# Peer layer: the third tile's gates scattered into the table, 64 lead blocks instead of 56, fused transposes in one group

## The chip, the cores and the metric

The kernel runs as one program on one core of a Trainium2 chip. TensorE (PE) multiplies matrices into PSUM, VectorE (DVE) and ScalarE (ACT) work element by element, GpSimd (POOL) issues the indirect DMAs, and SyncE (SP) issues most of the others. The metric is the device time of the program in microseconds. Before the change the median of three runs is 1563.1 us (1562.98 to 1564.54).

## The reference, cut to what matters

The layer takes 512 tokens of width 1024. Its first half (attention, mLSTM, output projection) is not touched except that it now also writes zeros. Its second half is a product-key mixture of 16,384 experts:

```python
def block(ht):                                  # 64 tokens at a time in the reference
    q = (ht @ w_q).reshape(T, PEER_HEADS, 2, PEER_HALF)
    s1 = jnp.einsum('thd,hkd->thk', q[:, :, 0], keys1)
    s2 = jnp.einsum('thd,hkd->thk', q[:, :, 1], keys2)
    v1, i1 = lax.top_k(s1, 16); v2, i2 = lax.top_k(s2, 16)
    cand = (v1[..., :, None] + v2[..., None, :]).reshape(T, 8, 256)
    cidx = (i1[..., :, None] * 128 + i2[..., None, :]).reshape(T, 8, 256)
    top, pos = lax.top_k(cand, 16)
    eidx = jnp.take_along_axis(cidx, pos, axis=-1)
    gate = jax.nn.softmax(top, axis=-1)
    act = gelu(jnp.einsum('thkd,td->thk', u[eidx], ht)) * gate
    return jnp.einsum('thk,thkd->td', act, v[eidx])
```

So each token picks 8 x 16 = 128 experts; for each, a row of `u` is dotted with the token, and a row of `v` is added with that weight.

## The kernel before, in words

The tokens are split. The first 192 (tile 0 and the first half of tile 1) fetch the rows they chose: 384 indirect DMAs of 128 rows of 4 KB (192 from `u`, 192 from `v`), one DVE instruction for each. The other 320 tokens (`TD`) are computed densely: all 16,384 experts, in 128 blocks (`NBLK`) of 128, each block a load of 512 KB from `u` and one of 512 KB from `v`.

Of a `u` block PE makes eight transposes into PSUM, ACT copies them rounded to the fast matmul format (`hi_slots`, the high part), and the rest (`lo_slots`, the low part) comes in one of two ways. Either DVE subtracts the high part, or PE adds the high part times minus one onto the transposes (`lead_less`: two matmuls of 512 columns) and ACT copies the sum. Then PE makes 16 score matmuls with the high part and 8 with the low part, 320 columns each, and ACT takes the GELU. Of a `v` block ACT makes the high part, DVE the low part, and PE 16 value matmuls of 512 columns, whose left side is the activation times the gate.

The gates of the 320 dense tokens lie in a table in DRAM (`gate_table`, 21 MB). It is made in steps of four tokens: DVE writes two one-hot matrices for each token (`hot_rows`, from the expert's two 7-bit halves), PE multiplies them (`gates`), ACT copies the result to SBUF, and SP stores 20 tokens at a time. There are 80 such steps for 320 tokens. The table is read back as 16 loads of 1.31 MB (`load_g`), one for eight blocks.

Three stretches follow one another:

- The **lead** (56 turns, `LEAD`): scores of blocks 0 to 55, their GELUs stored to DRAM; beside them DVE's top-16 selection of the four tiles in the order 0, 1, 2, 3 (each ready by turn `SEL_AT`), the 80 gate steps, and 34 row instructions. `LOW_BY_DVE` says whose low part DVE makes: 26 of the 56.
- The **fused** stretch (72 turns): the scores of block n and the values of an earlier block in each turn, and 282 row instructions, about 3.9 a turn. The transposes come in two groups of four, each with its own copy on ACT and its own subtraction of 512 columns on DVE.
- The **tail** (58 turns): values only; GELUs are loaded back, and the last 68 row instructions are made.

The order on each engine is fixed when the program is built. In the lead a clock kept in Python (`DVE_BEHIND`, `PE_BLOCK`, `PE_STEP`) decides between which selection instructions of DVE a turn's other work stands. `rows_by_turn` spreads the row instructions. The POOL queue issues row DMAs in their order, six ahead (`RG`); a slot comes free when DVE has used the row. SP issues the loads of `u`, `v`, gates and GELUs from rings of four (`RING`) and two.

## Time and profile before

| | |
|---|---|
| median of three runs | 1563.1 us |
| span of the profiled execution | 1563.7 us |
| first and second half of the layer up to the peer stage | 0 to about 393 us |
| lead, 56 turns | 393 to 741 us |
| fused stretch, 72 turns | 741 to 1326 us |
| tail, 58 turns | 1326 to 1548 us |
| end | 1548 to 1563.7 us |
| PE busy | 97% |
| DVE busy | 90% |
| DMA moved | 455.7 MB |

The profiled execution lies 0.6 us above the median. How to read the rows further down: a row of a timeline gives the start of an instruction (or of several alike), how long it took, the engine, the line, what it writes and reads, and in brackets the idle time before it and what ended it. Matmuls overlap, so what a group of matmuls costs is the distance from its start to the start of the next group, not its duration. A window's row gives, for a stretch, its length, the busy time of each engine with the number of instructions, the granted PE clock as a share of full speed, the DMA engines' mean busy share, and the GB/s they moved.

### The profile page before, as it was taken

Reading aid. Unit: us, or ns where it says so; the run is one execution under the profiler, and the core shown is the slowest. Engines: PE = TensorE matmul, PEld = TensorE weight load, DVE = VectorE, ACT = ScalarE, POOL = GpSimd, SP = SyncE. Lnnn points to the kernel's source line nnn. Section 1 sums busy time; section 2 is a strip of 40 time slices with the busy share of each in tenths; the row PEclk is TensorE's granted clock in tenths of the full one; section 3 lists DMA queues with packets and bytes.
Section 4 is the critical chain, followed back from the end, with each engine's and each line's share of the span. In section 5 each row is a group of like instructions: output and inputs, shape, how many; then the busy total and the mean of one; then the engine's idle time right before and its main releaser. Section 6 shows DMA issues by size and latency. Waiting matters only on the chain.

```text
span 1563.7 us, 23267 instructions
## 1 busy us (share of the span) xinstructions
PE 1512.8 (97%) x8404; PEld 1281.7 (82%) x8404; DVE 1401.7 (90%) x2988; ACT 596.5 (38%) x968; POOL 493.3 (32%) x422
## 2 busy tenths in 40 slices
PE   7999999899999999999999999999999999999996
PEld 5455654788899999999898999999999899787885
DVE  5887987799999999995999999999999999989997
ACT  3104431521555445543333333333333333334343
POOL 1000000232010411010555565555555555343330
PEclk9999999999999999999999999999999999999998
DMA  9864232230465788789999999999999999999993
GB/s 325 287 217 148 101 138 59 81 98 38 136 212 154 261 262 256 251 278 313 408 396 396 402 401 410 407 397 398 399 407 404 385 402 375 362 406 377 398 391 121
DMA packets 180570, 455.71 MB, mean 291 GB/s; under 512 B 15020, under 2 KB 81700, under 8 KB 178280
## 3 DMA queue, kind: packets, MB, share of 16 engines
q1 hardware_dynamic: 113600, 231.84, 41.2%
q0 software_dynamic: 57632, 209.78, 34.9%
q10 hardware_dynamic: 9224, 12.62, 2.4%
q8 instruction: 67, 1.10, 0.3%
q14 instruction: 47, 0.39, 0.1%
HBM read 421.63 MB, written 32.25 MB: 290 GB/s over the span
## 4 chain that ended last, share of the span: by engine, by line
PE 55%; DVE 13%; DMA 4%; issue 2%; ACT 1%; DVEq 0%; SPq 0%; POOL 0%; ACTq 0%; POOLq 0%
PE peer_psum L1656 13%; PE peer_psum L1660 7%; PE peer_psum L1716 6%; PE peer_psum L1723 6%; PE peer_psum L1731 6%; PE peer_psum L1668 4%; PE peer_psum L1703 3%; PE peer_psum L1720 3%; PE peer_psum L1726 3%; DVE s_all L1807 2%; DMA s_all<-in_peer_v 2%; PE peer_psum L1641 1%; DVE s_all L1902 1%; DVE s_in L1906 1%; DVE s_all L1904 1%
## 5 line engine op out<-in xcount | busy, mean ns | idle before, releaser
L1656 PE MATMUL peer_psum<-hH,hi_slots 128*128 128x320 f32 x1024 | 307.3, 314 | 5.1 <-ACT hi_slots L1599 2.1
L1656 PE MATMUL peer_psum<-hL,hi_slots 128*128 128x320 f32 x1024 | 302.0, 309 | 0.0
L1527 POOL DMA_INDIRECT hT<-in_peer_u,eidx x128 | 146.6, 1145 | 292.0 <-DVE dots L1798 251.5
L1563 ACT ACTIVATE hi_slots<-s_all 128x1024 fp32r<-128x1024 f32 x128 | 135.9, 1062 | 189.2 <-PE peer_psum L1731 172.0
L1527 POOL DMA_INDIRECT hT<-in_peer_v,eidx x128 | 149.6, 1169 | 177.6 <-DVE s_all L1807 164.7
L1656 PEld LDWEIGHTS peer_psum<-hH,hi_slots 128*128 128x128 f32 x1024 | 192.6, 188 | 9.7 <-issue 5.2
L1656 PEld LDWEIGHTS peer_psum<-hL,hi_slots 128*128 128x128 f32 x1024 | 192.6, 188 | 3.1 <-issue 0.2
L1660 PE MATMUL peer_psum<-hH,lo_slots 128*128 128x320 f32 x1024 | 171.2, 309 | 2.1 <-DVE lo_slots L1845 2.1
L1935 DVE TENSOR_TENSOR lo_slots<-s_all,hi_slots 128x1024 fp32r<-128x1024 f32 x128 | 156.3, 1221 | 17.5 <-ACT hi_slots L1563 15.9
L1807 DVE SCALAR_TENSOR_TENSOR s_all<-hT,coef,s_all 128x1024 f32<-128x1024 f32 x126 | 161.3, 1280 | 3.3 <-DMA hT<-in_peer_v,eidx 2.9
L1660 PEld LDWEIGHTS peer_psum<-hH,lo_slots 128*128 128x128 f32 x1024 | 156.6, 188 | 5.1 <-DVE lo_slots L1845 2.6
L1798 DVE CUSTOM_DVE_ANT_0 hT<-hT,lot 128x1024 f32<-128x1024 f32 x128 | 155.8, 1219 | 2.2 <-DMA hT<-in_peer_u,eidx 2.1
L1716 PE MATMUL peer_psum<-hi_slots,a_hi_lo 128*128 128x512 f32 x512 | 147.0, 408 | 4.7 <-ACT a_hi_lo L1596 4.7
L1551 ACT ACTIVATE s_all<-peer_psum 128x320 f32<-128x320 f32 x128 | 56.1, 438 | 244.5 <-PE peer_psum L1660 237.6
L1731 PE MATMUL peer_psum<-lo_slots,a_hi_lo 128*128 128x512 f32 x512 | 140.1, 394 | 0.0
L1723 PE MATMUL peer_psum<-hi_slots,a_hi_lo 128*128 128x512 f32 x512 | 140.1, 394 | 0.0
L1723 PEld LDWEIGHTS peer_psum<-hi_slots,a_hi_lo 128*128 128x128 f32 x512 | 99.0, 193 | 20.9
L1731 PEld LDWEIGHTS peer_psum<-lo_slots,a_hi_lo 128*128 128x128 f32 x512 | 99.0, 193 | 20.4
L1527 POOL DMA_INDIRECT more_rows<-in_peer_u,eidx x64 | 73.7, 1151 | 132.0 <-DVE dots L1798 128.9
L1596 ACT ACTIVATE a_hi_lo<-s_all 128x320 fp32r<-128x320 f32 x128 | 63.7, 497 | 128.9 <-DVE s_all L1961 98.5
L1716 PEld LDWEIGHTS peer_psum<-hi_slots,a_hi_lo 128*128 128x128 f32 x512 | 93.5, 194 | 21.4 <-issue 4.5
L1527 POOL DMA_INDIRECT more_rows<-in_peer_v,eidx x64 | 76.7, 1199 | 67.3 <-DVE s_all L1807 61.2
(318 smaller groups left out, 2856.6 us busy)
## 6 DMA issues: line engine op xcount, KB each, us to landing
ring<-in_peer_u SPq DMA_DIRECT2D x128, 512.0 KB
s_all<-in_peer_v SPq DMA_DIRECT2D x128, 512.0 KB
gate_table<-lot SPq DMA_DIRECT2D x16, 1280.0 KB, 7.1
lot<-gate_table SPq DMA_DIRECT2D x16, 1280.0 KB
gelu_table<-s_all ACTq DMA_DIRECT2D x56, 160.0 KB
s_in<-gelu_table SPq DMA_DIRECT2D x56, 160.0 KB
x_sb<-in_w_mod POOLq DMA_DIRECT2D x8, 1024.0 KB, 8.2
lot<-in_peer_wq SPq DMA_DIRECT2D x8, 1024.0 KB, 5.6
```

What stands on the lines that cost most here:

```text
L1527: pool.indirect_dma_start(rows_of(j), None, A[table][0], bass.IndirectOffsetOnAxis(eidx[:, k:k + 1], 0)).then_inc(rows_in[j % RG], 16)
L1563: func(H[:, slot_of(w), :], vb[:, w % RING, :], ACT.Copy).then_inc(v_hi, 1)
L1596: func(aHL[:, w % 2, :, 0], a[:, w % 2, :], ACT.Copy).then_inc(a_hi, 1)
L1656: mm(ps[:, bank, 0:TD], H[:, b, c * P:(c + 1) * P], h[:, c, T0:T], start=(c == 0 and h is hH), stop=False)
L1660: last = mm(ps[:, bank, 0:TD], L[:, b, c * P:(c + 1) * P], hH[:, c, T0:T], start=False, stop=(c == DC - 1))
L1668: last = mm(ps[:, 6 + m % 2, :].rearrange("p (i t) -> p t i", t=GT)[:, k, :], onehot[:, m % NHOT, k, 0, :], onehot[:, m % NHOT, k, 1, :], ...
L1716: mm(y_bank(g, h), aH[:, NB + g * P:NB + (g + 1) * P], H[:, s, h * 512:(h + 1) * 512], start=first, stop=False)
L1723: mm(y_bank(g, h), aL[:, NB + g * P:NB + (g + 1) * P], H[:, s, h * 512:(h + 1) * 512], start=False, stop=False)
L1731: last = mm(y_bank(g, h), aH[:, NB + g * P:NB + (g + 1) * P], L[:, s, h * 512:(h + 1) * 512], start=False, stop=final)
L1798: v.tensor_tensor_reduce(out=rows_of(j), in0=rows_of(j), in1=(h_rows if j < K else keep["h_rows_b"]), scale=1.0, scalar=0.0, op0=ALU.mult, ...
L1807: v.scalar_tensor_tensor(out=y0[:, i, :], in0=rows_of(j), scalar=c, in1=y0[:, i, :], op0=ALU.mult, op1=ALU.add).then_inc(row_done, 1)
L1935: v.tensor_tensor(L[:, s, :], vb[:, w % RING, :], H[:, s, :].bitcast(F32), ALU.subtract).then_inc(v_lo, 1)
```

## The change: what it does

- The gates of tile 3's 128 tokens are no longer made by one-hot matmuls (80 gate steps become 48). DVE computes for each of the 128 x 128 gates its place in the table (`g_place`, `g_index`), and POOL adds them with 128 indirect DMAs, each of 128 single numbers (`add_gates`; 16 for each head). A head's DMAs wait until the previous head's have landed. That part of the table is set to zero earlier: 16 DMAs of POOL in the first half of the layer, 8.4 MB.
- Tile 3 is selected first (`SEL_ORDER`), then 0, 1, 2; the turns `SEL_AT` change with it. A stage of the table holds 16 tokens instead of 20.
- The first gate load is issued after the lead's loop, behind a wait for all additions.
- `LEAD` is 64 instead of 56: the lead has 64 turns, the fused stretch 64, the tail 66. DVE makes the low part in 40 of the 64 lead turns. 24 row instructions stand in the lead instead of 34, 280 in the fused stretch instead of 282 (4.4 a turn), 80 in the tail instead of 68.
- In the fused stretch the eight transposes come in one group, after the first value matmuls. ACT makes one copy of 1024 columns and DVE one subtraction of 1024. In every third fused turn (`LESS`, 21 turns) PE subtracts with two matmuls of 512 columns (`turn_less`), and ACT copies the low part instead of DVE.

```diff
+SCATTERED = (3,)
-TB = 20
+TB = 16
-LEAD = 56
-SEL_AT = {0: 12, 1: 26, 2: 32, 3: 39}
+LEAD = 64
+SEL_ORDER = (3, 0, 1, 2)
+SEL_AT = {3: 11, 0: 20, 1: 30, 2: 46}
-LOW_BY_DVE = [n for n in range(LEAD) if 25 <= n < 35 or n >= 40]
+LOW_BY_DVE = [n for n in range(LEAD) if n >= 46 or n >= 12 and n % 3]
+LESS = [n for n in range(LEAD, NBLK) if n % 3 == 0]
-ROWS_LEAD, ROWS_TAIL = (24, 10), 68
+ROWS_LEAD, ROWS_TAIL = (12, 12), 80
-STEPS_OF = {1: NB // GT, 2: P // GT, 3: P // GT}
+STEPS_OF = {t: (NB if t == 1 else P) // GT for t in range(1, SCATTERED[0])}
+HEADS_AT = {-1: [(3, 0), (3, 1)], **{4 * h: [(3, h + 1)] for h in range(1, PH - 1)}}
...
+            pool.wait_ge(S["consts"], CONSTS)
+            for g in range(NBG):
+                span = (NTB - NTB_HOT) * BG * TB
+                pool.dma_start(G_table[g, :, NTB_HOT:NTB, :].rearrange("p q n -> p (q n)").rearrange("p (k n) -> p k n", n=512),
+                               nothing[:].unsqueeze(1).broadcast_to([P, span // 512, 512])).then_inc(keep["g_zeroed"], 16)
...
-                if it == G_END + 2:
-                    for i in range(2):
-                        sp.wait_ge(g_stored[i], 16 * (NTB // 2))
-                    load_g(0)
...
+            for i in range(2):
+                sp.wait_ge(g_stored[i], 16 * (NTB_HOT // 2))
+            for t in SCATTERED:
+                sp.wait_ge(g_added[t], 16 * K)
+            load_g(0)
             for w in range(2, RING):
                 load_v(w)
             load_g(1)
...
+            def add_gates(t, h):
+                if h == 0:
+                    pool.wait_ge(keep["g_zeroed"], 16 * NBG)
+                    pool.wait_ge(sel_ready, SEL_ORDER.index(t) + 1)
+                else:
+                    pool.wait_ge(g_added[t], 16 * PTOP * h)
+                for k in range(PTOP):
+                    s, i = h * PTOP + k, SCATTERED.index(t)
+                    pool.indirect_dma_start(G_flat, bass.IndirectOffsetOnAxis(g_index[:, i, s:s + 1], 0),
+                                            top[:, t, h, k:k + 1], None, compute_op=ALU.add).then_inc(g_added[t], 16)
+            for t, h in HEADS_AT.get(-1, ()):
+                add_gates(t, h)
             pool.wait_ge(eidx_ready, 1)
             for j in range(NROWS):
+                for t, h in HEADS_AT.get(j, ()):
+                    add_gates(t, h)
...
                 if n < NBLK:
-                    act.wait_ge(half_turned, n - LEAD + 1)
+                    act.wait_ge(u_turned, n + 1)
                     act.wait_ge(u_done, n)
-                    func(H[:, 0, 0:512], ps[:, 6 + n % 2, :], ACT.Copy).then_inc(ua_high, 1)
+                    func(H[:, 0, :], turned, ACT.Copy).then_inc(both_high, 1)
...
-                if n < NBLK:
-                    act.wait_ge(u_turned, n + 1)
-                    func(H[:, 0, 512:D], ps[:, 7 - n % 2, :], ACT.Copy).then_inc(ub_high, 1)
+                if n in LESS:
+                    act.wait_ge(u_less, lows_by_pe(LEAD - 1) + less_before(n) + 1)
+                    func(L[:, 0, :], turned, ACT.Copy).then_inc(u_low, 1)
...
+            def turn_less(n):
+                pe.wait_ge(both_high, n - LEAD + 1)
+                for i in range(2):
+                    last = mm(ps[:, 6 + i, :], minus_one[:], H[:, 0, i * 512:(i + 1) * 512],
+                              start=False, stop=True, skip_group_check=True)
+                last.then_inc(u_less, 1)
...
-                if n < NBLK:
-                    dve.wait_ge(ua_high, n - LEAD + 1)
-                    v.tensor_tensor(L[:, 0, 0:512], ps[:, 6 + n % 2, :], H[:, 0, 0:512].bitcast(F32), ALU.subtract).then_inc(ua_low, 1)
...
-                    dve.wait_ge(ub_high, n - LEAD + 1)
-                    v.tensor_tensor(L[:, 0, 512:D], ps[:, 7 - n % 2, :], H[:, 0, 512:D].bitcast(F32), ALU.subtract).then_inc(ub_low, 1)
+                    if n not in LESS:
+                        dve.wait_ge(both_high, n - LEAD + 1)
+                        v.tensor_tensor(L[:, 0, :], turned, H[:, 0, :].bitcast(F32), ALU.subtract).then_inc(both_low, 1)
```

First place: PE, one fused turn before, from the first value matmuls on. `ring` holds the `u` block, `a_hi_lo` the gated activations; what stands in brackets is what the instruction waits for.

```order
L1716 MATMUL peer_psum<-hi_slots,a_hi_lo 128x512 [waits a_hi,v_hi]
L1716 MATMUL peer_psum<-hi_slots,a_hi_lo 128x512 x3
L1703 MATMUL peer_psum<-ident,ring 128x128 [waits s_ready]
L1703 MATMUL peer_psum<-ident,ring 128x128 x3
L1720 MATMUL peer_psum<-hi_slots,a_hi_lo 128x512 [waits a_lo]
L1720 MATMUL peer_psum<-hi_slots,a_hi_lo 128x512
L1723 MATMUL peer_psum<-hi_slots,a_hi_lo 128x512 x4
L1726 MATMUL peer_psum<-lo_slots,a_hi_lo 128x512 [waits v_lo]
L1726 MATMUL peer_psum<-lo_slots,a_hi_lo 128x512
L1731 MATMUL peer_psum<-lo_slots,a_hi_lo 128x512 x4
L1656 MATMUL peer_psum<-hH,hi_slots 128x320 [waits ua_low,ub_high,ua_high]
```

PE in the changed kernel, a fused turn of the third kind (with `turn_less`), from the transposes on:

```order
L1745 MATMUL peer_psum<-ident,ring 128x128 [waits s_ready,u_in2]
L1745 MATMUL peer_psum<-ident,ring 128x128 x7
L1771 MATMUL peer_psum<-hi_slots,a_hi_lo 128x512 [waits a_lo]
L1771 MATMUL peer_psum<-hi_slots,a_hi_lo 128x512
L1774 MATMUL peer_psum<-hi_slots,a_hi_lo 128x512 x4
L1753 MATMUL peer_psum<-hi_slots,minus_one 128x512 [waits both_high]
L1753 MATMUL peer_psum<-hi_slots,minus_one 128x512
L1778 MATMUL peer_psum<-lo_slots,a_hi_lo 128x512 [waits v_lo]
L1778 MATMUL peer_psum<-lo_slots,a_hi_lo 128x512
L1783 MATMUL peer_psum<-lo_slots,a_hi_lo 128x512 x4
L1699 MATMUL peer_psum<-hH,hi_slots 128x320 [waits u_low,both_high]
```

All eight transposes now stand between the first and the second part of the value matmuls, and the whole low part must be there before the first score matmul. In the other two turns of three the L1753 rows are missing and the last row waits for `both_low`, DVE's subtraction.

Second place: POOL, from the start of the peer stage, before.

```order
L1511 IOTA iota_i 128x128
L1527 DMA hT<-in_peer_u,eidx 128x1024 [waits eidx_ready]
L1527 DMA hT<-in_peer_u,eidx 128x1024 x3
L1527 DMA more_rows<-in_peer_u,eidx 128x1024 x2
L1517 DMA eidx<-chosen_u 64x64 [waits eidx_ready]
L1527 DMA hT<-in_peer_u,eidx 128x1024 [waits row_done] x4
```

The same place in the changed kernel; L1548 is a gate addition, L1570 a row.

```order
L1548 DMA gate_table<-top,g_index 5242880x1 [waits sel_ready,g_zeroed]
L1548 DMA gate_table<-top,g_index 5242880x1 x15
L1548 DMA gate_table<-top,g_index 5242880x1 [waits g_added3]
L1548 DMA gate_table<-top,g_index 5242880x1 x15
L1570 DMA hT<-in_peer_u,eidx 128x1024 [waits eidx_ready]
L1570 DMA hT<-in_peer_u,eidx 128x1024 x3
L1548 DMA gate_table<-top,g_index 5242880x1 [waits g_added3]
L1548 DMA gate_table<-top,g_index 5242880x1 x15
L1570 DMA more_rows<-in_peer_u,eidx 128x1024 x2
L1560 DMA eidx<-chosen_u 64x64 [waits eidx_ready]
L1570 DMA hT<-in_peer_u,eidx 128x1024 [waits row_done] x2
```

Two heads' additions stand ahead of the first row, and one more head ahead of every fourth row up to the 24th.

## Rows read from the trace of the kernel before

**Rows 1.** The page's head and part 1: span, and busy time of each engine.
```profile
span 1563.7 us, 23267 instructions
PE 1512.8 (97%) x8404; PEld 1281.7 (82%) x8404; DVE 1401.7 (90%) x2988; ACT 596.5 (38%) x968; POOL 493.3 (32%) x422
```

**Rows 2.** Windows: stretch, length, busy times, PE clock, DMA share, GB/s.
```profile
393.00:741.00 348.00, 339.55 (x2499) 332.66 (x2499) 317.65 (x950) 172.25 (x234) 46.27 (x41) 1.00 0.73 236
741.00:1326.00 585.00, 579.86 (x3429) 527.84 (x3428) 557.93 (x798) 219.54 (x360) 322.24 (x282) 1.00 1.02 400
1326.00:1548.00 222.00, 217.29 (x930) 177.04 (x929) 200.97 (x254) 87.75 (x121) 79.21 (x64) 1.00 0.93 359
815.00:845.00 30.00, 29.50 (x177) 26.81 (x176) 27.01 (x46) 10.19 (x17) 15.59 (x14) 1.00 1.02 409
152.00:220.00 68.00, 66.75 (x293) 41.46 (x292) 60.62 (x125) 31.63 (x95) 0.00 (x0) 1.00 0.35 124
```

**Rows 3.** Timeline of PE in the lead: transposes (L1641) and gate matmuls (L1668).
```profile
416.78 1.03 PE L1641 MATMUL peer_psum<-ident,ring 128*128 128x128 f32 x8
421.64 1.04 PE L1641 MATMUL peer_psum<-ident,ring 128*128 128x128 f32 x8
...
607.88 4.87 PE L1668 MATMUL peer_psum<-s_all 128*128 128x128 f32 x40
612.59 1.04 PE L1641 MATMUL peer_psum<-ident,ring 128*128 128x128 f32 x8
...
729.02 1.03 PE L1641 MATMUL peer_psum<-ident,ring 128*128 128x128 f32 x8
...
733.42 1.03 PE L1641 MATMUL peer_psum<-ident,ring 128*128 128x128 f32 x8
```

**Rows 4.** Timeline of PE, one fused turn from its first score matmul on.
```profile
906.55 0.31 PE L1656 MATMUL peer_psum<-hH,hi_slots 128*128 128x320 f32 x1
...
910.07 0.60 PE L1703 MATMUL peer_psum<-ident,ring 128*128 128x128 f32 x4
910.42 1.19 PE L1716 MATMUL peer_psum<-hi_slots,a_hi_lo 128*128 128x512 f32 x4
...
911.80 0.72 PE L1720 MATMUL peer_psum<-hi_slots,a_hi_lo 128*128 128x512 f32 x2
...
914.68 0.31 PE L1656 MATMUL peer_psum<-hH,hi_slots 128*128 128x320 f32 x1
```

**Rows 5.** Timeline of PE in the tail, two turns' first value matmuls.
```profile
1443.76 1.09 PE L1716 MATMUL peer_psum<-hi_slots,a_hi_lo 128*128 128x512 f32 x4
...
1447.48 1.09 PE L1716 MATMUL peer_psum<-hi_slots,a_hi_lo 128*128 128x512 f32 x4
```

**Rows 6.** Waits in the tail: who waited for what, us, times, longest.
```profile
ACT hi_slots L1563 <- DMA s_all<-in_peer_v: 13.0, 5, 6.3
```

**Rows 7.** The page's part 5: gate instructions of DVE, row DMAs of POOL.
```profile
L1838 DVE TENSOR_SCALAR s_all<-iota,lot 128x128 f32<-128x128 f32 x320 | 88.8, 341 | 0.0
L1834 DVE TENSOR_TENSOR s_all<-iota,lot 128x512 f32<-128x512 f32 x80 | 54.6, 683 | 1.4 <-PE peer_psum L1668 1.3
L1527 POOL DMA_INDIRECT hT<-in_peer_u,eidx x128 | 146.6, 1145 | 292.0 <-DVE dots L1798 251.5
```

**Rows 8.** DMA issues: KB, and us from issue to landing.
```profile
pos_i<-in_positions POOLq DMA_DIRECT2D x1, 2.0 KB, 3.5
```

**Rows 9.** Timeline of DVE, a fused turn: L1949 starts it.
```profile
903.86 0.69 DVE L1949 TENSOR_TENSOR lo_slots<-peer_psum,hi_slots 128x512 fp32r<-128x512 f32 x1
...
910.44 1.22 DVE L1798 CUSTOM_DVE_ANT_0 hT<-hT,lot 128x1024 f32<-128x1024 f32 x1
...
911.58 0.69 DVE L1949 TENSOR_TENSOR lo_slots<-peer_psum,hi_slots 128x512 fp32r<-128x512 f32 x1
```

**Rows 10.** Timeline of ACT and of DVE in the lead, behind the transposes of 729.02.
```profile
730.12 1.02 ACT L1538 ACTIVATE hi_slots<-peer_psum 128x1024 fp32r<-128x1024 f32 x1 [0.46 <-PE peer_psum L1641]
731.17 1.22 DVE L1845 TENSOR_TENSOR lo_slots<-peer_psum,hi_slots 128x1024 fp32r<-128x1024 f32 x1 [3.16 <-ACT hi_slots L1538]
```

More of the change, by code:

```diff
@@ L77, with less_before @@
 TILES = [0, 2, 3, 1]
-FIN = NBLK + 4
+FIN = NBLK + 16
 RG = 6
 NROWS = 2 * (K + KB)
-STEPS_OF = {1: NB // GT, 2: P // GT, 3: P // GT}
+STEPS_OF = {t: (NB if t == 1 else P) // GT for t in range(1, SCATTERED[0])}
 EIDX_B_AT = RG
 LATE = 2
+def less_before(n):
+    return sum(k in LESS for k in range(LEAD, n))
 def lows_by_pe(n):
     return sum(k not in LOW_BY_DVE for k in range(n + 1))
-def tile_of(m):
-    return 1 if m < STEPS_OF[1] else 2 if m < STEPS_OF[1] + STEPS_OF[2] else 3
 def spread(n, turns):
@@ L245, in mix_block @@
         mod_sum = sb("mod_sum", [P, 4, 512])
+        nothing = sb("nothing", [P, 512])
         bias_if = sb("bias_if", [MH, 2])
@@ L1696, in _, with turn @@
                     gates(m)
-                for t in range(1, NT):
+                for t in STEPS_OF:
                     if it == SEL_AT[t]:
                         turn_choice(t)
-            def turn(n, half):
-                for c in range(4):
-                    last = tr(ps[:, 6 + (n + half) % 2, c * P:(c + 1) * P], ub[:, n % RING, (4 * half + c) * P:(4 * half + c + 1) * P], ident[:])
-                last.then_inc((half_turned, u_turned)[half], 1)
+            def turn(n):
+                for c in range(DC):
+                    last = mm(turned[:, c * P:(c + 1) * P], ub[:, n % RING, c * P:(c + 1) * P], ident[:], is_transpose=True,
+                              start=(c % 4 == 0), stop=(c % 4 == 3), skip_group_check=True)
+                last.then_inc(u_turned, 1)
+            def turn_less(n):
[4 more added lines that the diff above has]
+                last.then_inc(u_less, 1)
             def value(w, part):
@@ L1766, in _ @@
             step = Chain(dve, chain)
-            dve.wait_ge(iota_ready, 1)
-            step(v.tensor_copy(iota[:], iota_i[:]))
+            dve.wait_ge(iota_ready, 2)
+            step.put(v.tensor_copy(iota[:], iota_i[:]))
+            step(v.tensor_scalar(lane[:, 1:2], lane[:, 0:1], TB - 1, None, ALU.bitwise_and))
+            step(v.tensor_copy(lane_at[:], lane[:]))
+            first = (NTB_HOT * BG) * TB
+            step(v.tensor_scalar(lane_at[:, 0:1], lane_at[:, 0:1], float(BG), float(first), ALU.mult, ALU.add))
+            step(v.scalar_tensor_tensor(out=lane_at[:, 0:1], in0=lane_at[:, 1:2], scalar=1.0 - BG, in1=lane_at[:, 0:1],
+                                        op0=ALU.mult, op1=ALU.add))
             rest = pool_a[:, 4 * D:4 * D + NT * P].rearrange("p (t n) -> p t n", t=NT)
@@ L1878, in beside @@
                     lead_block()
-            for t in range(NT):
+            for t in SEL_ORDER:
                 cap = SEL_AT[t]
```

108 lines of the change are left out of this document (70 added, 38 removed).

## The prediction
> **What bounds the kernel now.** I read the busy shares first, then windows by stretch, then PE's timeline, and only then the waits. PE is busy 97% of 1563.7 us and DVE 90% [rows 1], so PE's own work is the first candidate. A busy share doesn't say whether PE runs at its pace, so I took distances between starts. A lead turn costs PE 4.86 us where it subtracts itself and 4.40 us where DVE does; the 40 gate matmuls of one turn are five steps (640 of them are 80 steps), 4.71 us, so 0.94 us a step [rows 3]. A fused turn costs 8.13 us: 3.52 us for 24 score matmuls, 4.61 us for 16 value matmuls and two groups of transposes [rows 4]. A tail turn is 3.72 us [rows 5].
>
> The sums say how much is waiting. Lead: 30 x 4.86 + 26 x 4.40 + 80 x 0.94 = 335.4 of 348 us, so 12.6 us of waits. Fused: 70 x 8.13 = 569.1, and 15.9 us for the first two turns, which have no values and stand open to ACT and DVE. Tail: 58 x 3.72 = 215.8 of 222 us, 6.2 us of waits; there ACT waited 13.0 us for `v` loads [rows 6]. So PE bounds all three stretches.
>
> The second reading decides this case. In the fused stretch the DMA engines move 400 GB/s at a busy share of 1.02, and in a stretch of 30 us without a pause 409 GB/s [rows 2]. DMA stands 2% behind PE. In the lead it moves only 236 GB/s [rows 2].
>
> **The change part by part.** The time is summed against the profiled execution, 1563.7 us.
>
> *Lead.* Gone: 32 gate steps, 32 x 0.94 = 30.1 us of PE. Added: eight turns. New sum: 24 x 4.86 + 40 x 4.40 + 48 x 0.94 = 337.7 us, 2.3 us more than before. PE's saving is spent on the eight blocks. DVE loses 32 gate steps at (88.8 + 54.6) / 80 = 1.79 us [rows 7], 57 us, and ten rows at 1.14 us [rows 9], and gains 14 subtractions at the same 1.14: 52 us less in a stretch of 348. Its waits should shrink, but not vanish, since ACT's Exp for each tile and the start remain: I take 8 us (bounds 2 and 25, the upper one if the new places of the subtractions between the selection steps are missed twice as often). 345.7 instead of 348: **-2.3 us**.
>
> *Zeros.* 16 x 128 x 4 KB = 8.4 MB, issued behind POOL's last selects in the first half, where DMA moves 124 GB/s at a share of 0.35 [rows 2]. At the free 285 GB/s it takes 29 us beside PE's work. I cost it at 0; if it all stood in the path it would be 8.4 / 409 = 20.5 us.
>
> *Additions.* 128 DMAs of POOL. The trace has no adding DMA. The nearest rows: a row DMA costs POOL 1.15 us [rows 7], and a DMA of 512 single numbers lands 3.5 us after its issue [rows 8]. At 1.15 us the first two heads take 32 x 1.15 + 3.5 = 40 us. They begin when tile 3 is settled, in turn 11 at about 393 + 11 x 4.86 = 446 us, and end at 487 us. Queued behind them is row 0, which DVE wants in turn 24, at about 393 + 24 x 4.8 = 508 us. So 21 us are free. After that rows are wanted every 10 us (12 in 25 turns), a head every four rows: 16 x 1.15 + 3.5 + 4 x 1.15 = 27 of 40 us. The last head lands before the lead ends, so SP's new wait before the first gate load holds nothing up: cost 0. The bounds are 0 and the price of additions that run one after the other, below.
>
> *First gate load.* It is issued some 7 us before the lead ends, behind two `u` and two `v` loads: 4 x 0.52 + 1.31 = 3.4 MB, 8.3 us at 409. DVE needs it in the second fused turn, over 7 us into the stretch. Cost 0; up to 3.
>
> *One group of transposes.* Eight in one group in the lead cost 4.40 - 3.52 = 0.88 us [rows 3, 4]; two groups of four in a fused turn 4.61 - 3.72 = 0.89 us [rows 4, 5]. The merge is worth 0.01 us a turn: nothing. What it does is shorten the time in which ACT and DVE must work. The last transpose ends 1.03 us after the first began, ACT starts 0.07 later, takes 1.02, DVE starts 0.03 later and takes 1.22 [rows 3, 10]; about 2.6 us after the next group's start the low part is there. PE has 914.68 - 911.80 = 2.88 us of value matmuls to put in between [rows 4]. 0.3 us is left, if DVE comes in time.
>
> *DVE in the fused stretch.* A turn with four rows takes it 911.58 - 903.86 = 7.72 us, of which a row is 1.14 [rows 9]. With 4.375 rows, and no subtraction in every third turn, the mean is 3.16 + 4.99 - 0.38 = 7.77 us against PE's 8.28. But a turn with five rows and its own subtraction needs 8.86 against 8.13: it is 0.73 late, 0.43 after the margin, at most 16 times: 7 us at the worst.
>
> *PE in the fused stretch.* 62 x 8.13 + 15.9 + 21 subtractions at 4.86 - 4.40 = 0.46 us (9.7) = 530 us.
>
> *DMA in the fused stretch.* Before: 585 us x 400 = 234 MB. Now eight `u` and eight `v` blocks fewer (8.4 MB), two rows (1.0) and one gate load (1.3): 223.3 MB. In 530 us that would be 421 GB/s. At the 409 measured it takes 546 us. So the bound moves from PE to DMA, and 16 us of PE's saving turn into waiting for rows and blocks. DVE's 7 us fall under that. With 3 us for turns that don't fill the DMA engines I take 549 instead of 585: **-36 us** (bounds 530 and 562, the latter if the rate stays at 400 and 3 us come on top).
>
> Of the ceiling the Trainium skill ("DMA: Bandwidth & Descriptors", section on bandwidth) says otherwise: one 16 MB load measured 425 GB/s. By it these bytes would take 525 us, less than PE's 530, and the stretch would be PE's (the first rival). The trace shows 409 at best over 30 us.
>
> *Tail.* Eight turns more. Each took 222 / 58 = 3.83 us with its waits: 66 x 3.83 = 252.8. Rows go from 68 to 80, 1.21 a turn instead of 1.17, where `v` loads are late already [rows 6]: 254 instead of 222: **+32 us** (bounds 246, PE alone, and 260).
>
> Sum: 1563.7 - 2.3 - 36 + 32 = 1557.4 us. The profiled execution lies 0.6 above the median, so **1557 us**.
>
> **The rivals.**
> 1. *DMA can do more.* 409 was only what was asked for in that stretch. Then the fused stretch is PE's 530 plus 3: 1563.7 - 2.3 - 52 + 32, **1541 us**. For it: hardly any wait of DVE or PE names a row or `u` load now. Against: the share is 1.02.
> 2. *DVE comes too late for the one subtraction.* Slower. Place: PE's first score matmul, in 43 turns. If DVE is one row (1.14 us) late each time, PE loses 0.84 x 43 = 36 us on 530: 566 instead of 549, **1574 us**. It decides from 0.3 us of lateness plus the 0.25 us a turn that DMA costs anyway. Against: DVE's mean of 7.77.
> 3. *Additions cost more than 1.8 us each* (1.15 plus 21 / 32). Then row 0 is late, DVE stands in its fixed order, and PE waits for low parts. At 2.5 us: 22 us for the first rows and three heads at 8 us over the 40: **about 1600 us**; at 3.5 us in series, 448 us of additions, the lead would end some 150 us late.
> The Trainium skill (same page, its specifications) speaks for this rival: below 512 B a DMA engine reads, modifies and writes. No row here shows an addition, and the 3.5 us for 512 numbers speak for a small price.
> 4. *The lead's waits grow* to 20 us or the zeros cost some: **1566 us**, and the change gives nothing.
>
> **How the numbers follow.** The forecast 0.42 (own range 1550 to 1565), rival 1 0.18, rival 2 0.14, rival 3 0.10, rival 4 0.16. The range 1541 to 1580 leaves out rival 3 and the outer halves of rivals 1 and 2, 0.2 in all. A measurement tells 0.2%, 3.1 us, from no change. Faster: 0.32 of the forecast's 0.42 and all of rival 1, 0.50. Same: 0.08, a little of rival 2, and 0.09 of rival 4, 0.19. Slower: the rest, 0.31.
>
> **What would show it.** Right: a window in the middle of the fused stretch at 405 to 410 GB/s throughout, its 64 turns in 545 to 552 us, and waits of DVE on `in_peer_u,eidx` and `in_peer_v,eidx` rows that were near nothing; a lead of about 346; tail turns of 3.8 us. DMA above 415 GB/s and 533 us show rival 1; idle of PE before score matmuls with `lo_slots` as releaser while rows are on time shows rival 2; POOL's additions above 1.8 us and a DVE wait for row 0 show rival 3. I'm wrong if the fused stretch takes under 540 or over 560 us.

## The result and the profile after

The kernel after takes 1662.6 us (median of 4 runs, 1658.4 to 1668.7), the kernel before on the same chip 1563.8 us. The ratio is 1.063, 95% interval 1.061 to 1.066: slower by 99 us, where 1557 us was forecast.

The page of the kernel after, head and part 1 (before: [rows 1]):

```profile
span 1666.9 us, 22662 instructions
PE 1507.4 (90%) x8175; PEld 1266.4 (76%) x8175; DVE 1334.6 (80%) x2747; ACT 584.2 (35%) x879; POOL 748.2 (45%) x568
```

PE and DVE have less work than before (5 and 67 us), and the span is 103 us longer. So the time did not go into work of theirs but into waiting. Windows by stretch (start and end, length, busy time of PE, PEld, DVE, ACT, POOL, then PE's granted clock, DMA share, GB/s; before: [rows 2]):

```profile
393.00:834.00 441.00, 346.94 (x2503) 341.82 (x2502) 276.11 (x802) 159.66 (x214) 239.37 (x162) 0.89 0.61 164
834.00:1400.00 566.00, 535.61 (x3089) 479.27 (x3088) 503.70 (x678) 208.22 (x279) 357.13 (x278) 0.99 1.01 397
1400.00:1651.00 251.00, 246.91 (x1052) 200.04 (x1051) 231.51 (x291) 99.82 (x135) 93.38 (x77) 1.00 0.96 372
900.00:1000.00 100.00, 96.11 (x559) 85.67 (x558) 89.08 (x141) 38.02 (x51) 61.02 (x50) 1.00 1.03 409
540.00:580.00 40.00, 0.00 (x0) 0.00 (x0) 0.00 (x0) 0.00 (x0) 32.99 (x24) 0.50 0.35 53
```

The lead takes 441 us instead of 348, the fused stretch 566 instead of 585, the tail 251 instead of 222: +93, -19, +29. The last row is the one to stop at: for 40 us PE, DVE and ACT all stand still, and POOL alone works. In that window the granted clock is 0.50, which is the lower of its two levels (1.2 instead of 2.4 GHz), with PE idle before and in it.

The waits of PE over the whole program (engine, line, who was waited for: us, times, longest) give the sum:

```profile
PE peer_psum L1703 <- DVE lo_slots L1906: 90.8, 4, 61.9
PE peer_psum L1699 <- DVE lo_slots L2042: 29.8, 22, 3.4
```

L1703 is a turn's last group of score matmuls; in the lead it is the first that needs the low part, which DVE makes at L1906. L1699 is the group before it, and in the fused stretch it waits for the whole low part (L2042). Before had 2.1 us of the lead's wait in all:

```profile
PE peer_psum L1660 <- DVE lo_slots L1845: 2.1, 1, 2.1
```

PE's timeline (start, length, instruction, in brackets the idle time before it) shows two large holes:

```profile
490.64 1.70 PE L1703 MATMUL peer_psum<-hH,lo_slots 128*128 128x320 f32 x5 [25.11 <-DVE lo_slots L1906]
...
588.17 2.23 PE L1703 MATMUL peer_psum<-hH,lo_slots 128*128 128x320 f32 x7 [61.95 <-DVE lo_slots L1906]
```

A wait for DVE says only who came last. What DVE did stands in its own timeline, around the second hole:

```profile
515.88 1.23 DVE L1906 TENSOR_TENSOR lo_slots<-peer_psum,hi_slots 128x1024 fp32r<-128x1024 f32 x1
517.02 1.81 DVE L1967 TENSOR_REDUCE s_in<-s_all 128x32 f32<-128x1600 f32 x1
585.17 0.23 DVE L1975 CAST chosen_u<-s_in 128x128 uint32<-128x128 f32 x1 [66.34 <-DMA eidx<-chosen_u]
...
586.90 2.35 DVE L1906 TENSOR_TENSOR lo_slots<-peer_psum,hi_slots 128x1024 fp32r<-128x1024 f32 x2
```

DVE was not busy. At tile 2's step it has to overwrite `chosen_u`, and waits (L1973 and L1974) until tile 1's late choices have been copied out of it. That copy is a DMA of POOL (L1560). POOL's timeline shows where it stands:

```profile
478.98 2.46 POOL L1548 DMA_INDIRECT gate_table<-top,g_index  x1 [82.25 <-DVE top L1877]
481.75 1.55 POOL L1548 DMA_INDIRECT gate_table<-top,g_index  x1 [0.30 <-issue]
...
508.96 1.56 POOL L1548 DMA_INDIRECT gate_table<-top,g_index  x1 [0.30 <-issue]
513.99 1.55 POOL L1548 DMA_INDIRECT gate_table<-top,g_index  x1 [3.48 <-DMA gate_table<-top,g_index]
...
576.59 1.55 POOL L1548 DMA_INDIRECT gate_table<-top,g_index  x1 [0.30 <-issue]
578.45 0.99 POOL L1570 DMA_INDIRECT more_rows<-in_peer_u,eidx  x1 [0.30 <-issue]
579.75 0.97 POOL L1570 DMA_INDIRECT more_rows<-in_peer_u,eidx  x1 [0.30 <-issue]
580.72 0.62 POOL L1560 DMA_DIRECT2D eidx<-chosen_u  x1
```

The copy is behind three heads of additions, 48 DMAs, and six rows. Tile 1's choices lie ready from 487 us, the copy leaves at 580.7 and has landed when DVE goes on at 585.2. An addition takes POOL 1.55 us and 0.30 us to the next, 1.85 us from start to start, where the sum had 1.15. The wait of DVE was in the kernel before as well, with only rows ahead of the copy, which left at 457.2; there it cost nothing that shows.

The first hole has another cause, in DVE's order. The additions wait 82.25 us for tile 3's gates, which DVE settles at 477.8 (L1875 to L1877), and DVE's first low part comes at 489.4; PE was there 25 us earlier:

```profile
477.27 0.29 DVE L1875 TENSOR_REDUCE tsum<-top 128x8 f32<-128x128 f32 x1
...
489.37 1.21 DVE L1906 TENSOR_TENSOR lo_slots<-peer_psum,hi_slots 128x1024 fp32r<-128x1024 f32 x1
```

No idle time stands before either: DVE was at the selection of tiles 0 and 1, as written. The planner sets a block's due time to the later of its own clock and the last due time (L1916, the same line in both kernels), so each long selection step moves all later due times away from PE's. Before, DVE's first low part was in turn 25, after two settled tiles; now it is in turn 13.

### The profile page after: what moved, and what is told of

It is laid out like the page before. It is cut to its first block, busy times and chain, and to the rows that moved or that the text cites. A ratio compares the mean times of both kernels' runs of the same rounds, so it can differ in the third digit from the quotient of the medians.

```text
span 1666.9 us, 22662 instructions
## 1 busy us (share of the span) xinstructions
PE 1507.4 (90%) x8175; PEld 1266.4 (76%) x8175; DVE 1334.6 (80%) x2747; ACT 584.2 (35%) x879; POOL 748.2 (45%) x568
## 4 chain that ended last, share of the span: by engine, by line
PE 35%; DVE 15%; DMA 13%; POOL 6%; issue 4%; ACT 1%; DVEq 0%; SPq 0%; ACTq 0%; POOLq 0%
PE peer_psum L1699 11%; PE peer_psum L1703 5%; POOL gate_table L1548 5%; DMA s_all<-in_peer_v 4%; DMA hT<-in_peer_v,eidx 3%; DVE s_all L1868 3%; PE peer_psum L1767 3%; DMA hT<-in_peer_u,eidx 3%; PE peer_psum L1774 3%; PE peer_psum L1783 3%; PE peer_psum L1711 3%; PE peer_psum L1684 2%; DVE hT L1859 2%; PE peer_psum L1745 2%; DMA more_rows<-in_peer_u,eidx 1%
## 5 line engine op out<-in xcount | busy, mean ns | idle before, releaser
L1699 PE MATMUL peer_psum<-hH,hi_slots 128*128 128x320 f32 x1024 | 316.0, 322 | 29.8 <-DVE lo_slots L2042 29.8
L1699 PE MATMUL peer_psum<-hL,hi_slots 128*128 128x320 f32 x1024 | 307.1, 313 | 0.0
L1548 POOL DMA_INDIRECT gate_table<-top,g_index x128 | 206.6, 1614 | 124.1 <-DVE top L1877 82.2
L1703 PE MATMUL peer_psum<-hH,lo_slots 128*128 128x320 f32 x1024 | 174.0, 313 | 90.8 <-DVE lo_slots L1906 90.8
L1570 POOL DMA_INDIRECT hT<-in_peer_v,eidx x128 | 165.4, 1292 | 145.5 <-DVE s_all L1868 121.5
L1699 PEld LDWEIGHTS peer_psum<-hH,hi_slots 128*128 128x128 f32 x1024 | 196.8, 192 | 44.4 <-issue 43.0
L1703 PEld LDWEIGHTS peer_psum<-hH,lo_slots 128*128 128x128 f32 x1024 | 158.5, 191 | 94.2 <-DVE lo_slots L1906 92.3
L1570 POOL DMA_INDIRECT hT<-in_peer_u,eidx x128 | 156.5, 1222 | 155.3 <-DVE dots L1859 139.2
L1699 PEld LDWEIGHTS peer_psum<-hL,hi_slots 128*128 128x128 f32 x1024 | 197.1, 192 | 0.3
L1767 PE MATMUL peer_psum<-hi_slots,a_hi_lo 128*128 128x512 f32 x512 | 140.6, 395 | 4.1 <-ACT a_hi_lo L1639 4.0
L1774 PE MATMUL peer_psum<-hi_slots,a_hi_lo 128*128 128x512 f32 x512 | 140.3, 395 | 0.0
L1570 POOL DMA_INDIRECT more_rows<-in_peer_v,eidx x64 | 80.8, 1262 | 79.2 <-DVE s_all L1868 73.8
L1302 POOL TENSOR_TENSOR wqL<-lot,wqH 128x2048 fp32r<-128x2048 f32 x7 | 32.2, 4598 | 185.7 <-DVE wqL L1319 141.6
```

Of the source, the lines that this page charges most:

```text
L1548: pool.indirect_dma_start(G_flat, bass.IndirectOffsetOnAxis(g_index[:, i, s:s + 1], 0), top[:, t, h, k:k + 1], None, compute_op=ALU.add).t ...
L1570: pool.indirect_dma_start(rows_of(j), None, A[table][0], bass.IndirectOffsetOnAxis(eidx[:, k:k + 1], 0)).then_inc(rows_in[j % RG], 16)
L1699: mm(ps[:, bank, 0:TD], H[:, b, c * P:(c + 1) * P], h[:, c, T0:T], start=(c == 0 and h is hH), stop=False)
L1703: last = mm(ps[:, bank, 0:TD], L[:, b, c * P:(c + 1) * P], hH[:, c, T0:T], start=False, stop=(c == DC - 1))
L1767: mm(y_bank(g, h), aH[:, NB + g * P:NB + (g + 1) * P], H[:, s, h * 512:(h + 1) * 512], start=first, stop=False)
L1774: mm(y_bank(g, h), aL[:, NB + g * P:NB + (g + 1) * P], H[:, s, h * 512:(h + 1) * 512], start=False, stop=False)
```

## The experiments

In all of them the lines of one profiled run are read beside the medians. Own buffer, due times straight, no additions, fewer rows and plain writes were run once each; of the kernels that were run four times or more, the times lie 3 to 14 us apart, so a difference of a few us to a single run is not told from scatter, and the stretches of the traces say more there. With the new buffer or other edits the line numbers of the kernel shift by one or more. Where stretches are compared, three marks are used: PE's first transposes of the lead, the end of its first wait in the fused stretch, and the start of the last score matmul. By these marks the lead takes 351 us in the kernel before, the fused stretch 582, the rest 238; in the kernel after 441, 561 and 268.

| run | median us | lead | fused | rest |
|---|---|---|---|---|
| before | 1562 to 1566 | 351 | 582 | 238 |
| after | 1662.6 | 441 | 561 | 268 |
| own buffer | 1600.5 | 376 | 564 | 266 |
| due times straight | 1608.8 | 383 | 557 | 270 |
| both | 1586.4 | 363 | 560 | 269 |
| no additions | 1588.0 | 376 | 552 | 266 |
| both, heads spread | 1587.6 | 370 | 555 | 267 |
| both, heads spread, plain writes | 1571.5 | 350 | 554 | 269 |
| both, no additions | 1568.1 | 349 | 561 | 269 |

**The two causes, each alone and together.**

```
# own buffer: chosen_b holds tile 1's choices, for POOL's copy and sel
-  if SEL_ORDER.index(t) == SEL_ORDER.index(1) + 1:
-      dve.wait_ge(eidx_b_in, 16)
-  ins = v.tensor_copy(chosen_u[:, 0, :], slots)
+  cu = chosen_b if t == 1 else chosen_u
+  ins = v.tensor_copy(cu[:, 0, :], slots)
...
# due times straight
-  due = (max(due, clock) if it else due) + PE_BLOCK + PE_STEP * len(STEPS[it])
+  due = due + PE_BLOCK + PE_STEP * len(STEPS[it])
```

> Tile 1's choices get a buffer of their own, so that DVE no longer waits at tile 2's step until the DMA that copies tile 1's late choices has landed behind 48 additions on POOL's queue. Theory A (that wait is most of the loss): PE's hole of 62 us before block 24 or so goes, the lead takes 375 to 390 us instead of 441 and the whole about 1600 (1590 to 1610). Rival 1 (POOL's additions are themselves the bound, the wait only shows it): the hole moves to the first gate load or to the rows, and the whole stays above 1640. Rival 2 (PE's holes cost more than themselves, since the granted clock is 0.50 to 0.82 behind them): more than 62 us goes, 1575 to 1590.

Measured: 1600.5 us, -62 us, as theory A said. The hole of 61.95 us is gone, the one of 25 is there (23.5 us), and the lead is 65 us shorter. Rivals 1 and 2 fall: what the lower clock behind the hole costs is some 3 us (see the last section), too little to see in the total.

> The planner of DVE's order adds up its due times as before instead of moving them on to its own clock at each selection step, so that tile 3's table columns and the first low parts stand earlier in DVE's order. Theory B (25 us of the loss is DVE coming late to the first low parts because of that order): the waits of 25.1, 2.9 and 0.9 us at the first low parts go, the additions start near 446 instead of 479, but the 62 us hole stays or shrinks by what POOL starts earlier (33 us): about 1637 with the hole whole, about 1605 if the hole shrinks by 33. Rival: the order makes no difference, since DVE is simply full in that stretch: 1655 to 1665, and the waits turn up some blocks later.

Measured: 1608.8 us, -54 us. (The words "as before" are a mistake of mine: the kernel before has the same line. What the change altered is the work that the rule orders.) The first waits for low parts shrink from 25.1 and 2.9 us to 1.0 and 2.7; the large hole becomes two, 9.96 us behind row 0, which DVE awaits for 11.89 us, and 18.11 us behind the copy, awaited for 21.77 us. The additions start 20 us earlier (at 458.5 instead of 479.0), and DVE reaches the copy's wait later. The case with the hole shrunk is the right one.

> Both edits, tile 1's choices in their own buffer and due times added up straight. Theory A with B: both losses of the lead go (62 + 29 us), the lead takes about 350 us and the whole 1570 to 1580, a few us above the kernel before since the fused stretch gives 19 us and the tail takes 29. Rival (the additions bound POOL or the gate table comes late): a wait at the first gate load of 10 to 40 us, 1590 to 1620.

Measured: 1586.4 us, ratio 1.014 (1.012 to 1.016): 76 of the 99 us are back, but not all that was expected. Two edits of 62 and 54 us give 76 together, since both work on the same hole. What remains in the lead is in DVE's timeline of this run:

```profile
527.11 1.23 DVE L1860 CUSTOM_DVE_ANT_0 hT<-hT,lot 128x1024 f32<-128x1024 f32 x1 [11.97 <-DMA hT<-in_peer_u,eidx]
```

That is row 0, issued at 520.9 behind 32 additions, and PE waits 10.02 us for a low part right after it (at 533.26). This is the place that the prediction's rival 3 named.

**What the additions cost beyond that.**

```
# no additions: the 128 DMAs and the waits for them are left out
-  for k in range(PTOP):
-      pool.indirect_dma_start(G_flat, ..., compute_op=ALU.add)
-  sp.wait_ge(g_added[t], 16 * K)
```

> The kernel after without the 128 DMAs that add tile 3's gates into the table (tile 3's gates for their experts are left out of the sum). The copy of tile 1's choices then stands behind 6 row DMAs alone. Theory A: the 62 us hole goes as with the own buffer, and since the additions cost nothing beyond that wait, the whole is that of the own buffer, 1595 to 1605. Rival 1 (the additions cost the DMA engines or POOL something of their own): 10 to 30 us below the run with the own buffer. Rival 3 (theory B wrong as well: DVE's late low parts hang on the additions): the waits of 25 us at the first low parts go too, 1575.

Measured: 1588.0 us, 12.5 below the own buffer. The 62 us go, the 25 us stay (23.4), so theory B's hole does not hang on the additions, and rival 1 is right as well: the additions cost 12 us of their own, all in the fused stretch (552 instead of 564 us), where the second turn waited 9.4 us with them and 2.5 without. Both are single runs; the traces show the place of 7 of the 12 us.

**Does the order on POOL's queue do it?**

```
-HEADS_AT = {-1: [(3, 0), (3, 1)], **{4 * h: [(3, h + 1)] for h in range(1, PH - 1)}}
+HEADS_AT = {-1: [(3, 0)], **{3 * h: [(3, h)] for h in range(1, PH)}}
```

> As the run with both edits, and on POOL's queue one head of additions (16) stands ahead of row 0 instead of two, the others after every third row instead of every fourth. In the run with both edits DVE waited 11.97 us for row 0, which stood behind 32 additions, and PE then 10.02 us for a low part; the second fused turn waited 6.99 us. Theory A2 (rows behind additions are what is left of the lead's loss): row 0 is issued near 490 instead of 521, both waits go, the last addition ends near 722 instead of 743, and the whole falls by 12 to 17 us to 1570 to 1575. Rival (what the lead wins is lost again to the DMA engines, which are at a share of 1.02 in the fused stretch): 1580 to 1587.

Measured: 1587.6 us, ratio 1.015 (1.012 to 1.019): no gain over 1586.4. The wait for row 0 is gone and stands elsewhere. DVE of this run:

```profile
711.47 1.23 DVE L1860 CUSTOM_DVE_ANT_0 hT<-hT,lot 128x1024 f32<-128x1024 f32 x1 [12.54 <-DMA hT<-in_peer_u,eidx]
...
744.74 1.23 DVE L1860 CUSTOM_DVE_ANT_0 hT<-hT,lot 128x1024 f32<-128x1024 f32 x1 [14.12 <-DMA hT<-in_peer_u,eidx]
```

PE waits 5.42 and 7.73 us behind these two. My rival had the total right and the reason wrong. The waits are in the lead, not in the fused stretch, and POOL's timeline shows the row of the second one leaving at 740.42, right behind the last head, where DVE had been waiting for it since 730.6:

```profile
738.57 1.54 POOL L1549 DMA_INDIRECT gate_table<-top,g_index  x1 [0.30 <-issue]
740.42 1.00 POOL L1571 DMA_INDIRECT hT<-in_peer_u,eidx  x1 [0.30 <-issue]
```

So the row was issued late, and the DMA engines, at a share of 0.88 from 705 to 750 us, are not what held it up until then.

> As the run with the heads spread, but all 64 low parts of the fused stretch by DVE (LESS empty) instead of 43 by DVE and 21 by TensorE. Theory DMA (the fused stretch is set by its transfers at 400 GB/s): within 3 us of it. Theory DVE (DVE's 503 us of work plus its waits of 41 us for rows set the stretch): 21 more subtractions of 1.22 us, 10 to 26 us slower. Theory PE (TensorE's own work sets it): 21 times 0.4, 6 to 9 us faster.

Measured: 1592.8 us, 5 us above the heads spread, the intervals (1.016 to 1.022 and 1.012 to 1.019) just overlapping. By the totals no theory alone fits: PE's own gets the sign wrong, DMA's is passed by 2 us, DVE's gives twice as much. The traces are clearer. By the marks the fused stretch takes 554.7 us here and 555.4 with the heads spread, and the rest of the difference lies before and behind it. PE's waits for low parts in the fused stretch, here and, below, with the heads spread:

```profile
PE peer_psum L1700 <- DVE lo_slots L2042: 33.3, 38, 2.5
```
```profile
PE peer_psum L1700 <- DVE lo_slots L2042: 24.1, 21, 2.5
```

PE has 21 times 0.46 us less to do, waits 9 us more, and the stretch stays as long. That speaks for theory DMA: something other than PE's work sets it. That TensorE takes every third low part is worth nothing that shows in this stretch.

```
# fewer rows: POOL skips these DMAs, DVE works on the old content
+DROPPED = [j for j, turn in enumerate(TURN_OF) if turn < NBLK and j >= K + KB + RG and j % 3]
```

> As the run with the heads spread, but of the value rows that arrive in the fused stretch two in three have no DMA (71 rows of 0.52 MB are left out, all in its last 26 turns; DVE works on what the buffer holds, so its work is the same). Theory DMA: those turns go from about 8.85 us to what TensorE needs, about 8.3, 12 to 16 us in all, and TensorE's waits for low parts go there. Theory DVE or PE: within 3 us of the run with the heads spread.

Measured: 1586.4 us in a single run, as with the heads spread, but its lead began 4 us later and its rest took 3 us more. The fused stretch takes 550 instead of 555 us, and the last 26 turns, from which the rows are gone, 8.56 instead of 8.88 us each. Windows of this run and, behind it, of the heads spread:

```profile
1055.00:1255.00 200.00, 196.10 (x1150) 176.23 (x1149) 189.60 (x215) 76.44 (x102) 68.90 (x50) 1.00 0.78 283
```
```profile
1055.00:1255.00 200.00, 189.59 (x1089) 168.60 (x1089) 182.19 (x206) 75.19 (x100) 125.66 (x100) 0.99 1.01 393
```

With over a quarter less to move PE is busy 98% instead of 95%. Transfers do hold it up, but PE's own work stands 3% behind them in this window and DVE's 5%, and theory DMA's 12 to 16 us are more than the 5 to 8 that were there to have.

> As the run with the heads spread, but the 128 indirect DMAs write the gates instead of adding them (where two heads of a token chose the same expert, the second gate takes the place of the sum). Theory 'the addition is dear': POOL's time a piece falls from 1.54 us to near a row's 0.95 to 1.0. Theory '128 single numbers are dear': it stays at 1.5 to 1.6. The whole stays within 5 us in both, if the additions are off the path by then.

Measured: 1571.5 us, 16 us faster, and theory "the addition is dear" holds (page, part 5; before it the row of the heads spread):

```profile
L1549 POOL DMA_INDIRECT gate_table<-top,g_index x128 | 210.4, 1644 | 103.4 <-DVE top L1878 61.6
```
```profile
L1549 POOL DMA_INDIRECT gate_table<-top,g_index x128 | 151.4, 1183 | 101.0 <-DVE top L1878 61.7
```

1.64 us become 1.18 in the mean (0.97 at its most frequent, as a row), which is 59 us of POOL, and the lead's waits for low parts fall from 17.7 to 4.6 us. My "within 5 us, if the additions are off the path" was wrong: they are on it, by POOL's fullness. The next three runs ask whether another order can help.

```
# timed heads
+HEADS_AT = {-1: [(3, 0)], **{j: [(3, h)] for h, j in zip(range(1, PH), (2, 5, 8, 11, 15, 20, 24))}}
# first head written: on top of it
-  compute_op=ALU.add
+  compute_op=ALU.add if h else ALU.bypass
# lead of 60, on the timed heads
+LEAD = 60;  ROWS_LEAD, ROWS_TAIL = (12, 10), 74
```

> As the run with both edits, but the heads stand on POOL's queue where the next row is not yet wanted: one ahead of row 0, the others before rows 2, 5, 8, 11, 15, 20 and 24 (with the heads spread after every third row, DVE still waited 28.4 us for rows, 5.42 and 7.73 us of it reached PE, since rows 12 to 23 are wanted every 6 us and came every 10). Theory (POOL's queue order sets what is left of the lead's loss): the lead falls from 363 to 370 us to 350 to 355, as it had with the plain write, and the whole to 1570 to 1576. Rival (POOL is simply too full, 128 times 1.85 us and 24 rows of 1.25 us in the 290 us from the first addition to the end of the lead, so that any order only moves the wait): 1583 to 1588, the wait then at the last head or at the first gate load.

Measured: 1583.9 us (ratio 1.010 to 1.017). The rival holds: the lead has 4.5 us of waits for low parts, and the first two fused turns now wait 9.22 and 9.36 us, DVE there for a row behind the last head:

```profile
749.13 1.22 DVE L1860 CUSTOM_DVE_ANT_0 hT<-hT,lot 128x1024 f32<-128x1024 f32 x1 [12.28 <-DMA hT<-in_peer_u,eidx]
```

> As the run with timed heads, and the first head's 16 DMAs write instead of adding (nothing is there yet but zeros, so the sum is the same). From the plain write run a written gate costs POOL 1.18 us and an added one 1.64: 7 us less for POOL. Theory (POOL has room when its order is right): within 3 us of the timed heads. Rival (POOL full): up to 7 us faster.

Measured: 1582.1 us (1.009 to 1.014); within 2 us, inconclusive between the two. The first of the two waits fell to 3.87 us, the second stayed at 9.41.

How full POOL is shows a window of the timed heads, from the first addition to the last:

```profile
455.00:743.00 288.00, 281.81 (x2081) 278.36 (x2079) 217.56 (x537) 125.95 (x175) 239.35 (x153) 0.99 0.81 215
```

POOL's 153 instructions are busy for 239 of the 288 us, and 0.30 us before each make 46 more. 3 us are left over.

> As the run with timed heads, with a lead of 60 blocks instead of 64 (22 rows in the lead, 74 in the tail). By rows of these runs a block in the lead and tail costs 4.8 plus 3.72 us, and a fused turn 8.65: four blocks move, so -34 in lead and tail and +35 in the fused stretch if a turn keeps its time: the same within 5 us. Theory (POOL's additions hold the lead's end): the lead cannot shrink by 19 us, as the last addition ends near 730, which is where this lead would end; then 8 to 15 us slower. Rival (fewer rows a fused turn, 4.24 instead of 4.38, make it shorter): 5 to 8 us faster, 1565 to 1570.

Measured: 1591.9 us, 8 us slower, as the theory of POOL's additions said. (Here the gate groups of eight blocks no longer line up with the turns, so the gates of some blocks are others'; the work is the same.) The lead has no more waits than with 64 blocks, the last addition starts at 741.5, and a fused turn then waits 21.10 us.

**The price of what is left**, and a start three turns earlier.

```
# settled earlier, on the first head written
-SEL_AT = {3: 11, 0: 20, 1: 30, 2: 46}
+SEL_AT = {3: 8, 0: 20, 1: 30, 2: 46}
# rows to the tail, on top of it
+ROWS_LEAD, ROWS_TAIL = (12, 12), 88
+FIN = NBLK + 20
```

> The run with both edits (own buffer for tile 1's choices, due times added up straight) without the 128 additions (tile 3's gates for their experts are left out of the sum). Theory (what remains above the kernel before is half the additions' time on POOL, half the exchange of fused turns for tail turns): 1565 to 1571, lead 350, fused 552, tail 267. Rival (the additions no longer cost anything, the rest is all fused stretch and tail): 1580 to 1586.

Measured: 1568.1 us, ratio 1.0022 (1.0005 to 1.0039). The additions cost 18 us even without the two causes. The remaining 6 us over the kernel before by the medians, 1 to 6 by the interval, are all that the other parts of the change come to. The single run without additions alone took 1588.0, and DVE waited for no copy in it, so the 20 us between the two are the order's, with no addition in the kernel. (The profiled run, 1575 us, lies high among the 11 runs of 1563 to 1577; I take its lead from it, 349 us, but not its fused stretch.)

> As the run with the first head written, and tile 3 is settled in turn 8 instead of 11, so that POOL's first addition starts near 440 instead of 454. In that run the first two fused turns waited 3.87 and 9.41 us for rows behind the last head, whose last addition stood at 734.75. Theory (POOL is full, its start decides): the last addition moves to about 721, both waits go down to the 2.5 us of the other runs, 1570 to 1575. Rival (the waits at the first fused turns come from the DMA engines as the rows and loads crowd there, not from POOL): 1580 to 1583.

Measured: 1573.6 us, ratio 1.0065 (1.004 to 1.009), 8.5 us faster. The last addition starts at 725 instead of 735, the two waits are 2.49 and 3.42 us. POOL's start decides, as the theory said:

```profile
441.96 1.22 POOL L1549 DMA_INDIRECT gate_table<-top,g_index  x1 [46.89 <-DVE top L1878]
...
724.96 2.31 POOL L1549 DMA_INDIRECT gate_table<-top,g_index  x1 [0.30 <-issue]
```

> As the run settled earlier, with 88 rows in the tail instead of 80, so 272 in the fused stretch instead of 280 (token group 0's end moves from turn 144 to 148). Theory DMA (fused stretch at 400 GB/s): 8 rows of 0.52 MB, 1.3 us each, 10 us less there; in the tail DVE has 8 rows of 1.14 us more and room for them: 7 to 10 us faster. Theory PE and DVE (fewer rows alone gave 5 us for 71 rows): within 2 us.

Measured: 1569.8 us, ratio 1.0048 (1.0030 to 1.0066). 3.8 us faster by the medians, between the two theories; the two intervals overlap. By the marks the fused stretch takes 547 us and the rest 275, where the profiled run of the kernel before it, 5 us above its median, had 564 and 269. It is the best version with the additions, and it is not faster than the kernel before. No run was.

## Why the prediction was wrong

*The step that failed* is "Additions", with its words "Queued behind them is row 0 ... So 21 us are free" and "cost 0". Three things in it were wrong, in order of their price.

1. It named one instruction behind the additions and there are two. The copy of tile 1's choices stands there too, and DVE waits for it: 62 us (own buffer, -62). The copy's line is part of POOL's loop over the rows, and the waiting line of DVE lies in code that the change only rewrote. The rule to ask "who waits for what is queued behind it" was applied to the first instruction alone.
2. The start was taken as the turn in which tile 3 is settled, 446 us by PE's pace, and it came at 478 since DVE's written order put it there; with the due times straight it came at 458, and settled three turns earlier at 442. The same order made the first low part 25 us late. In the prediction this lies in the step "Lead", whose waits of 8 us (bounds 2 and 25) were 90.8. No trace of before can show it, but the order of the changed kernel does.
3. The price: 1.85 us from start to start instead of 1.15. The 0.30 us between two issues were left out, and adding costs 0.46 us more than writing. So 128 additions and 24 rows need 128 x 1.85 + 24 x 1.25 = 267 us of POOL by the most frequent values. The slower ones among them add some 20 us: in the timed heads' run POOL goes from the first addition to the end of the last in 290 us without a pause of over 2 us, and the lead ends there. The first two heads took 64 us and not 40. The run with both edits shows the whole sum for row 0: the additions began 9 us later than forecast, two heads with the wait between them took 66 us, the row itself landed 6 us after its issue, which the sum left out, and DVE wanted it 7 us later. 21 - 9 - 26 - 6 + 7 makes 13 us late, and DVE waited 12. The additions on such a queue are worth 18 us (both edits with and without additions); writing instead of adding gave 16 of them back, and no order of the queue took it away (heads spread, timed: within 3 us); only an earlier start did (-8.5).

Of the forecast's lead of 345.7 us, both edits without additions give 349 by marks that give before 351: without its additions the lead was right.

*One group of transposes* and *zeros*: no run tries them alone; nothing in the runs speaks against 0. The writes of zeros go out in the first half; the start of the lead lies between 392.6 and 397 us in kernels with the same first half, so up to 4 us can't be told from scatter.

*DMA in the fused stretch*: the mechanism as far as the runs show it right, the size off. 397 GB/s x 566 us = 224.7 MB, where 223.3 were forecast. But the rate of 409 GB/s [rows 2] is that of a good stretch. Before and after both have it over 100 us, and after 397 over the whole, with PE waiting for low parts (29.8 us, 22 times). Of these, 5.9 us are the first two turns, which waited before too, about 20 come right behind a wait of DVE for a row, and about 4 behind no such wait. The forecast's 549 us are measured as 566. Its upper bound, the rate of 400, gave 562. PE's own work is 3% behind (fewer rows): 62 turns at the 8.56 us of that run and its 18 for the first two would be 549 us, so rival 1's 533 and its 1541 us in all show in no run. The Trainium skill's 425 GB/s for one large load ("DMA: Bandwidth & Descriptors", section on bandwidth) is reached here for 10 us at most: 427 is the highest over 10 us, 416 over 30 and 410 over 100, all three with the due times straight.

*Tail*: +32 forecast, +29 by the windows, +30 by the marks. Right.

*The first gate load*: forecast 0 to 3. In after the last addition starts at 816.7, 17 us before the lead ends, and DVE waited 2.6 us for the load.

*Rival 2*: PE's waits for the one subtraction came to 29.8 us against 36, and the stretch to its 566 us, but by coincidence: rows, not DVE's work, stand before some 20 us of them. *Rival 3* had the engine and the sign, and its condition of 1.8 us was met by 0.05; at that price its working gives almost nothing. What made most of the 99 us was the coupling that it did not name. Its chance of 0.10 was too small for an operation that no row of the trace showed.

Two small sizes in the working were off without effect. A subtraction of 1024 columns was taken at a row's 1.14 us, where [rows 10] show 1.22, and the low part is there 2.5 us after the next group's start, not 2.6.

Added up, from before's 1564: the copy and the order together +76, the additions on a full POOL +18, and +5 as what is left for the exchange of eight fused turns for eight lead and tail turns and all other parts; the forecast had -6 for that. No run takes these other parts one by one.

## What to carry to other kernels

When a change puts instructions on an in-order queue, list everything behind them up to the end of the stretch, DMAs and copies that hand a buffer back too, and for each one who waits for it; a buffer that two engines share ties a queue that is full to an engine that isn't. Count an engine's sum of work between two dates before moving its pieces, with the mean and not the most frequent price: POOL had some 285 us for a slot of 290, and every order of it only moved the wait. A price for an operation that the trace doesn't show must reach at least to what the nearest row costs from start to start, and a chance of one in ten for the dear side is too little.

## What the runs showed of the hardware

- An indirect DMA of POOL that adds 128 single numbers takes it 1.54 to 1.55 us at its most frequent, 1.64 in the mean (heads spread; 1.61 in after). The same one that writes takes 0.97 and 1.18 (plain writes), a row of 4 KB in each of 128 partitions 0.94 and 1.26 (after). 0.30 us lie between two issues in all. So here the small DMA is hardly cheaper for POOL than the large one, and the adding one is dearer. The Trainium skill ("DMA: Bandwidth & Descriptors", section on SWDGE, HWDGE and iDMA) says that adding during a DMA is for GpSimd alone. By it this kernel can't move the additions to SP, and POOL's queue has to carry them; no run here tries it.
- Two heads that must not overlap cost 3.5 to 3.8 us between the last issue of one and the first of the next, where they stand directly behind each other (3.48 in after, 3.75 with the due times straight), 0.30 to 0.42 where four rows lie between (both edits), and up to 2.2 where three do (heads spread).
- With PE idle, the granted clock was 0.50 in the window of 540 to 580 us, and it stayed there for a while when PE was at work again, behind the hole that ended at 588.2:

```profile
588.00:592.00 4.00, 3.83 (x16) 3.79 (x17) 1.25 (x2) 1.27 (x2) 0.00 (x0) 0.50 0.00 0
592.00:600.00 8.00, 8.00 (x51) 7.90 (x50) 0.78 (x3) 5.12 (x7) 0.00 (x0) 0.87 0.36 119
```

  The second mean of 0.87 is 2 of 8 us at the lower level, so PE worked some 6 us at half speed. That is an estimate of 3 us lost, beside the 61.95 of the hole. The own buffer shortened the lead by 65 us and the total by 62, where after's runs alone lie 10 us apart.
